# Squared features stored whole, and split into high and low parts only after they are loaded again

**Profiler page.** One profiled execution on the slowest core, in us unless ns is written; L12 is line 12 of the kernel. 1 busy time (PEld: TensorE's weight loads), 2 busy tenths in 40 slices (PEclk: granted clock), 3 DMA queues, 4 the chain that ended last, 5 costly groups with the idle time before them and its releaser, 6 DMA issues.

```text
span 3061.8 us, 40178 instructions
## 1 busy us (share of the span) xinstructions
PE 3032.2 (99%) x14420; PEld 2452.6 (80%) x14420; DVE 2046.7 (67%) x2932; ACT 1078.6 (35%) x2015; POOL 1834.0 (60%) x1630
## 2 busy tenths in 40 slices
PE   8999999999999999999999999999999999999999
PEld 7777888887888888778888887888888777788887
DVE  6656585666666855565666666667769988797223
ACT  4223255554223421233355553223431345302102
POOL 5632457776777646433557776777545544486574
PEclk9999999999999999999999999999999999999999
DMA  5112236778776221112146777875211000111112
GB/s 167 50 42 55 71 116 190 251 251 299 253 249 248 75 87 54 43 47 86 47 134 223 249 268 276 251 249 206 57 45 49 28 28 28 32 46 51 45 62 83
DMA packets 397397, 389.82 MB, mean 127 GB/s; under 512 B 69776, under 2 KB 305296, under 8 KB 390288
## 3 DMA queue, kind: packets, MB, share of 16 engines
q1 hardware_dynamic: 343072, 266.39, 28.3%
q10 hardware_dynamic: 54128, 120.87, 10.9%
HBM read 267.33 MB, written 116.72 MB: 125 GB/s over the span
## 4 chain that ended last, share of the span: by engine, by line
PE 95%; DVE 3%; DMA 2%; ACT 1%; issue 1%; POOL 0%; SPq 0%; DVEq 0%; ACTq 0%; POOLq 0%
PE ring L1601 14%; PE ring L1603 14%; PE ring L1602 14%; PE ring L1915 4%; PE ring L1917 4%; PE ring L1916 4%; PE ring L1882 4%; PE ring L1883 4%; PE ring L1884 4%; PE aux L1601 3%; PE aux L1602 3%; PE aux L1603 3%; PE aux L1917 2%; PE aux L1916 2%; PE aux L1915 2%; PE aux L1882 2%
## 5 line engine op out<-in xcount | busy, mean ns | idle before, releaser
L1308 POOL TENSOR_TENSOR w_hi<-w_raw,ones_r 128x512 fp32r<-128x512 f32 (+3 forms) x296 | 324.8, 1097 | 587.8 <-PE ring L1603 517.6
L1311 POOL TENSOR_TENSOR w_lo<-w_raw,w_hi 128x512 fp32r<-128x512 f32 (+3 forms) x296 | 382.0, 1290 | 23.2
L1601 PE MATMUL ring<-Q_hi,w_hi 128*128 128x512 f32 x752 | 300.6, 400 | 0.0
L1603 PE MATMUL ring<-Q_hi,w_lo 128*128 128x512 f32 x752 | 293.7, 391 | 0.0
L1602 PE MATMUL ring<-Q_lo,w_hi 128*128 128x512 f32 x752 | 293.4, 390 | 0.0
L1601 PE MATMUL ring<-P_hi,w_hi 128*128 128x512 f32 x656 | 268.6, 409 | 1.6 <-DVE P_lo L2754 1.2
L1603 PE MATMUL ring<-P_hi,w_lo 128*128 128x512 f32 x656 | 256.6, 391 | 0.0
L1602 PE MATMUL ring<-P_lo,w_hi 128*128 128x512 f32 x656 | 256.5, 391 | 0.0
L3258 DVE SCALAR_TENSOR_TENSOR conv_out<-conv_in,taps,conv_out 128x1021 f32<-128x1021 f32 (+29 forms) x120 | 187.8, 1612 | 0.2
L1601 PEld LDWEIGHTS ring<-Q_hi,w_hi 128*128 128x128 f32 x752 | 141.3, 188 | 53.7 <-issue 26.3
L1603 PEld LDWEIGHTS ring<-Q_hi,w_lo 128*128 128x128 f32 x752 | 141.3, 188 | 30.1
(11 more groups left out here) (506 smaller groups left out, 8606.2 us busy)
## 6 DMA issues: line engine op xcount, KB each, us to landing
hid_scratch<-stages SPq DMA_DIRECT2D x336, 256.0 KB, 3.0
w_raw<-in_w_in SPq DMA_DIRECT2D x84, 512.0 KB, 3.8
q_slot<-hid_scratch ACTq DMA_DIRECT2D x42, 1024.0 KB, 6.5
p_slot<-hid_scratch ACTq DMA_DIRECT2D x42, 1024.0 KB, 6.3
w_raw<-in_w_down SPq DMA_DIRECT2D x64, 512.0 KB, 5.4
w_raw<-in_w_up SPq DMA_DIRECT2D x36, 512.0 KB, 5.4
up_raw<-in_w_up SPq DMA_DIRECT2D x28, 512.0 KB, 6.0
p_slot<-first_scratch ACTq DMA_DIRECT2D x12, 1024.0 KB, 8.1
```

The lines of the kernel that those rows point to most:

```text
L1308: g.tensor_tensor(w_hi[:, slot, ks], w_raw[:, slot, ks], one.broadcast_to([P, width, P]), ALU.mult).then_inc(w_hi_ready, 1)
L1311: g.tensor_tensor(w_lo[:, slot, ks], w_raw[:, slot, ks], w_hi[:, slot, ks].bitcast(F32), ALU.subtract).then_inc(w_ready, 1)
L1601: t.matmul(o, wh, xh, start=first, stop=False)
L1603: return t.matmul(o, wl, xh, start=False, stop=last)
```

**Timings so far.**

| | before |
|---|---|
| median of three runs | 3062.24 us |
| the profiled execution | 3063.52 us, span 3061.8 us |
| TensorE busy | 3032.2 us (99%) |
| VectorE busy | 2046.7 us (67%) |
| ScalarE busy | 1078.6 us (35%) |
| GpSimd busy | 1834.0 us (60%) |
| moved by DMA | 389.82 MB |
| clock granted to TensorE | 0.998 of full speed |

**Task.**

```python
hn = rmsnorm(h, norm2[i])
h = h + jnp.square(jax.nn.relu(hn @ w_up[i])) @ w_down[i]      # 1024 -> 4096 -> 1024
```

**Change tried.** The squared features and their differences are stored and loaded as one float32 tile each, in the first plain block and in all 14 up pairs, and no high or low part is made in the up stage any more. The scratch has half the size; six stage buffers of one tile stand where there were three of high and low parts. The squares and differences are written to these stages and no longer back to PSUM. Each tile is loaded into the place of its low part and split there: the four tiles of the first block within the last up pair, those of the next block around the plain products (five there, two within the first down pair), all others within the down block ahead of their use, after the last addition of the pair that follows the load (tiles 0 and 1, then 2 and 3, then 4, 5 and 6; in the last block two and two). The final norm's gain loads also signal another semaphore.

```diff
-            a.activation(to, to, ACT.Square).then_inc(up_squared, 1)
-            act.wait_ge(up_squared, squared_half(l, h_) + 1)
             act.wait_ge(first_stored[h_ % 2], 16 * (UP * l + h_ // 2))
-            a.activation(stage[:, 0], to, ACT.Copy).then_inc(hid_high, 1)
+            a.activation(first_stage[h_ % 2][:], bank[4 + h_ % 2], ACT.Square).then_inc(up_squared, 1)
...
+def loaded_in(q, j):
+    return FIRST_TILES[2 * j:2 * j + 2] if q == LAST_BLOCK else ((0, 1), (2, 3), (4, 5, 6), ())[j] if q < LAST_BLOCK else ()
+
+
+def split_in(q, j):
+    return loaded_in(q, j - 1) if j else ()
...
-            to = hid(q, x)
-            if q == 1:
-                to, src = to[:, :, 1], src[:, :, 1]
-            act.dma_start(to.bitcast(F32), src).then_inc(pieces_loaded[piece_of(q, x)], 16)
+            act.dma_start(hid(q, x)[:, :, 1].bitcast(F32), src).then_inc(pieces_loaded[piece_of(q, x)], 16)
...
             for m in range(DOWNS):
                 d, j = divmod(m, UP)
                 if m + 1 < DOWNS:
                     high_weights(l, m + 1, 0)
                 copy_product(l, UPS + m)
+                if m == 0:
+                    for x in (5, 6):
+                        raise_tile(l, 1, x)
                 if m + 1 < DOWNS:
                     high_weights(l, m + 1, 1)
+                for x in split_in(d + 2, j):
+                    raise_tile(l, d + 2, x)
                 raise_h(l, [HN3_ORDER[i] for i in HN3_AFTER.get(m, ())])
-                tiles = FIRST_TILES if d + 2 == LAST_BLOCK else range(7)
-                for x in tiles[2 * j:2 * j + 2]:
+                for x in loaded_in(d + 2, j):
                     load_hid(l, d + 2, x)
...
+        def lower_tile(l, q, x):
+
+            tile = hid(q, x)
+            dve.wait_ge(hid_high, split_no(l, q, x) + 1)
+            v.tensor_tensor(tile[:, :, 1], tile[:, :, 1].bitcast(F32), tile[:, :, 0].bitcast(F32), ALU.subtract).then_inc(hid_ready, 1)
...
             pair_sum(l, n, U2)
+            if m == 0:
+                lower_tile(l, 1, 5)
             pair_sum(l, n, U4)
+            if m == 0:
+                lower_tile(l, 1, 6)
             pair_sum(l, n, C22)
...
             add(F21, 2 * j + 1, 0)
+            for x in split_in(d + 2, j):
+                lower_tile(l, d + 2, x)
             lower_h(l, early[-1:])
...
             add_plain(l, 0)
             sum_out(l, UPS - 1, T4)
-            lower_out(l, UPS - 1, B21)
-            add_plain(l, 1)
-            lower_out(l, UPS - 1, T4)
-            for i in range(2, 2 * UP):
+            for i in range(1, 4):
                 add_plain(l, i)
-                lower_tile(l, i - 2)
-            lower_tile(l, 6)
+            for i in range(4, 2 * UP):
+                lower_tile(l, 1, i - 4)
+                add_plain(l, i)
+            lower_tile(l, 1, 4)
```

More of the change, by code:

```diff
@@ L164, with split_no @@
 OUTS = (B22, B11, T1, T3, T2, B21, T4)
-RAW_PAIRS = 2
-OUT_COUNT = 2 * UP + len(OUTS) * (UPS - RAW_PAIRS) + 7
+SPLITS = 2 * 4 + len(OUTS) * (BLOCKS - 1)
 B12 = 7
+MADE = (B22, B11, B12, T1, T3, T2, B21, T4)
 SQUARED = (B22, B11, B12, B21)
 SUMMED = (T1, T3, T2, T4)
[L170 to L187, removed]
+STAGES = 6
+def split_no(l, q, x):
+    return SPLITS * l + (4 + len(OUTS) * (q - 1) if q else 0) + tile_at(q, x)
 def squared_half(l, h):
@@ L202, in stage_of, with stores_ahead @@
 def stage_of(n, x):
[L204 to L210, removed]
+    return (len(MADE) * n + MADE.index(x)) % STAGES
+def stores_ahead(l, n, x):
+    stored = [i % STAGES == stage_of(n, x) and MADE[i % len(MADE)] != B12 for i in range(len(MADE) * UPS)]
+    return l * sum(stored) + sum(stored[:len(MADE) * n + MADE.index(x)])
 COMBOS = len(PRODUCTS) * UPS
@@ L656, in two_blocks @@
     tx_lo = {t: place(f"tx_lo{t}", [P, UP, HALF], F32R, at=at_P + at[1] * TILE) for t, at in tx_at.items()}
-    stages = place("stages", [P, 2 * KC, 2, HALF], F32R, at=at_Q)
-    stage_hi, stage_lo = ([stages[:, KC * e + i, 1] for i in range(STAGES)] for e in range(2))
+    stages = place("stages", [P, 2 * KC, 2, HALF], at=at_Q)
+    stage = [stages[:, KC * (i % 2) + i // 2, 1] for i in range(STAGES)]
     sum_s1 = place("sum_s1", [P, UP, P], at=at_Q + 3 * TILE + 2048)
@@ L662, in two_blocks @@
     up_raw = [place(f"up_raw{i}", [P, KC, P], at=at) for i, at in enumerate((at_sumsq, at_spare))]
-    first_stage = [place(f"first_stage{i}", [P, 2, HALF], F32R, at=at) for i, at in enumerate((at_spare, at_sumsq))]
+    first_stage = [place(f"first_stage{i}", [P, HALF], at=at) for i, at in enumerate((at_spare, at_sumsq))]
     at_row1 = ((at_spare, at_spare + 2048), (q_piece(1, UP, 1), q_piece(1, UP + 1, 1)))
@@ L728, in up_value @@
     def up_value(n, x):
-        return stage_lo[stage_of(n, T3 if x == B12 else x)].bitcast(F32) if x in (B12, T1, B21) else up_banks[x]
+        return stage[stage_of(n, x)]
     x12, x_t3, x_t2 = bank[1:4]
@@ L740, in two_blocks @@
     stats_d = nc.dram_tensor("stats_scratch", (DEPTH, 2, S, GROUPS, 4), F32, kind="Internal").ap()
-    hid_d = nc.dram_tensor("hid_scratch", (DEPTH, BLOCKS - 1, 7, P, 2, 2, HALF), F32, kind="Internal").ap()
-    first_d = nc.dram_tensor("first_scratch", (DEPTH, 4, P, 2, 2, HALF), F32, kind="Internal").ap()
+    hid_d = nc.dram_tensor("hid_scratch", (DEPTH, BLOCKS - 1, 7, P, 2, HALF), F32, kind="Internal").ap()
+    first_d = nc.dram_tensor("first_scratch", (DEPTH, 4, P, 2, HALF), F32, kind="Internal").ap()
     rope_d = nc.dram_tensor("rope_scratch", (4, 8, S), F32, kind="Internal").ap()
@@ L797, in two_blocks @@
     hid_ready = sem("hid_ready")
-    whole_made = sem("whole_made")
     s_made = sem("s_made")
@@ L880, in two_blocks @@
     y_taken = sem("y_taken")
-    ln_loaded = sem("ln_loaded")
     y_stat_step = sem("y_stat_step")
@@ L970, in stage_empty @@
         engine.wait_ge(prod_done, prod_half(l, 2 * UP - 2) + 1)
-        if stage_uses(l, n, x):
-            engine.wait_ge(stage_stored[stage_of(n, x)], 32 * stage_uses(l, n, x))
+        if stores_ahead(l, n, x):
+            engine.wait_ge(stage_stored[stage_of(n, x)], 16 * stores_ahead(l, n, x))
     def weights_done(engine, g):
@@ L1129, in store_first @@
             r, hf = UP_HALVES[h]
-            sp.wait_ge(hid_ready, out_half(l, h) + 1)
-            sp.dma_start(first_d[l, 2 * (r // 2) + hf][:, r % 2], first_stage[h % 2][:].bitcast(F32)).then_inc(first_stored[h % 2], 16)
+            sp.wait_ge(up_squared, squared_half(l, h) + 1)
+            sp.dma_start(first_d[l, 2 * (r // 2) + hf][:, r % 2], first_stage[h % 2][:]).then_inc(first_stored[h % 2], 16)
         def store_out(l, n, x):
[L1135 to L1149, removed]
+            if x in SQUARED:
+                sp.wait_ge(up_squared, squared_no(l, n, x) + 1)
+            else:
+                sp.wait_ge(sums_made, summed_no(l, n, x) + 1)
+            sp.dma_start(hid_d[l, n // 2, x][:, n % 2], up_value(n, x)).then_inc(stage_stored[stage_of(n, x)], 16)
         def load_p(l, hf):
@@ L1263, in _ @@
         for dst, src in ((ln_gain, ln_g_2), (ln_shift, ln_b_2)):
-            sp.dma_start(dst[:], src.partition_broadcast(P).rearrange("p o d -> p (o d)")).then_inc(ln_loaded, 16)
+            sp.dma_start(dst[:], src.partition_broadcast(P).rearrange("p o d -> p (o d)")).then_inc(small_loaded, 16)
         for t in range(7):
@@ L1887, in hid_at_hand @@
         def hid_at_hand(l, q, x):
-            if q == 1:
-                pe.wait_ge(hid_ready, split_no(l, x) + 1)
-            else:
-                pe.wait_ge(pieces_loaded[piece_of(q, x)], 16 * pieces_by(l, q, x))
+            pe.wait_ge(hid_ready, split_no(l, q, x) + 1)
         def pair_down(l, m):
@@ L2364, in raise_first @@
                 raise_sums(l, 0, TX_ORDER)
-            to, stage = bank[4 + h_ % 2], first_stage[h_ % 2]
             act.wait_ge(drained, drain_half(l, h_) + 1)
-            a.activation(to, to, ACT.Square).then_inc(up_squared, 1)
-            act.wait_ge(up_squared, squared_half(l, h_) + 1)
             act.wait_ge(first_stored[h_ % 2], 16 * (UP * l + h_ // 2))
-            a.activation(stage[:, 0], to, ACT.Copy).then_inc(hid_high, 1)
+            a.activation(first_stage[h_ % 2][:], bank[4 + h_ % 2], ACT.Square).then_inc(up_squared, 1)
             if k:
@@ L2376, in square_out @@
             act.wait_ge(drained, drain_pair(l, n, {B22: F22, B11: C11, B12: F12, B21: F21}[x]) + 1)
-            if x in (B12, B21):
-                stage_empty(act, l, n, T3 if x == B12 else x)
+            if x == B21 or n:
+                act.wait_ge(sums_made, summed_no(l, n if x == B21 else n - 1, T2) + 1)
+            stage_empty(act, l, n, x)
             a.activation(up_value(n, x), up_banks[x], ACT.Square).then_inc(up_squared, 1)
[L2381 to L2394, removed]
         def raise_combo(l, c):
@@ L2447, in load_hid @@
                 act.wait_ge(up_low, COMBOS * (l + 1))
-                for y in (T2, B21, T4):
```

(75 more changed lines are left out.)

**Effect.** New time over old: 1.0039, so close to no change.

| | before | after |
|---|---|---|
| median | 3062.73 us (six runs) | 3075.03 us (six runs, 3071.51 to 3077.1) |
| ratio, 95% interval | | 1.0039 [1.0028, 1.005] |
| the profiled execution | | 3076.82 us, span 3075.1 us |
| TensorE busy | | 3035.8 us (99%) |
| VectorE busy | | 2107.0 us (69%) |

A forecast was written before the change was run, and what follows sets the result against it. TensorE, busy 99% of the span, was taken to set the end. Terms of -6, +10 and +7 us summed to +11 us, settled at +7 us: 3069 us, 8 times in 10 between 3053 and 3084 us.

The forecast's parts named there:

- three terms: Over two layers: -6 us at the hand-over, +10 us in six blocks per layer, +7 us in the last block.
- The work taken from the up products: Up stage: splits, copies and half the scratch traffic taken away are off the path, helping only at the hand-over.
- The hand-over from the plain down products to the paired ones: Plain to paired down products: 6 of 10 us of TensorE's waits for additions to h won, over both layers.
- A split costs about 1.6 us beside GpSimd: VectorE in the down pairs: 46 more splits per layer, each about 1.6 us, between 1.21 alone and 2.99 at worst.
- VectorE has 3.5 us before TensorE misses the second sum: Between down pairs: two splits (3.2 us) fit, three (4.8 us) lose 0.7 to 1.3 us per block, about 10 us.
- The last paired block loses 7 us: Last block: VectorE already full, four splits add about 6 us, perhaps 3.5 us reaching TensorE per layer, 7 us in all.
- The sum by these prices: Whole kernel: -6 + 10 + 7 = +11 us, settled at +7 us because a split may be nearer 1.21 us.
- The rival that was named: Splits of 1.21 us fit, last block absorbs four, hand-over nearly all won: 3054 us; faster by over 0.2% given 0.26.

**Why the prediction was right.**

It said slower, 3069 us with a range from 3053 to 3084 us, and 3075.03 us was measured against 3062.73 us before, a ratio of 1.0039 [1.0028, 1.005]. The mechanism that it gave for the loss is the one that the runs show; for the gain it saw half of it. Its three terms, one gain and two costs, were each too small, and that their sum came out near is in part luck.

The main cause is that the new splits of loaded tiles stand on VectorE ahead of a sum that TensorE waits for. (Of a split, VectorE has the subtraction that makes a tile's low part.) Behind the last additions of each of six middle blocks per layer three splits took 4.57 us. The next pair's second sum, without which the sixth of that pair's seven products cannot start, came 0.7 to 0.8 us too late, 12 times. In the last paired block, where VectorE had no idle time left, two waits of 1.4 and 2.8 us per layer followed. TensorE's waits for that sum went from 0.4 to 17.4 us. With the third split moved behind the second sum, no work changed, the 12 waits vanished and the kernel took 3065.62 us. With the last block's four subtractions nearly removed it took 3063.36 us. With both, it took 3053.59 us, against 3075.03 - 9.4 - 11.7 = 3053.9 us if the two add.

TensorE runs the same matmuls in the same order in both kernels, so the starts of the same matmuls in the two profiled executions show where the time went (us, first and second layer):

| stretch | before | after | difference, both layers |
|---|---|---|---|
| hand-over: first plain down product to first product of the second paired block | 68.56, 67.93 | 61.95, 61.94 | -12.6 |
| the next five paired blocks | 190.40, 190.40 | 195.75, 195.75 | +10.7 |
| the last paired block and the 24 matmuls behind it | 43.52, 43.52 | 50.77, 51.02 | +14.8 |

2.2 us of the last row are the sixth middle block's wait: with the last block's subtractions nearly removed, the stretch was still 1.09 us longer per layer. So the three terms are -12.6, +12.9 and +12.6 us, together +12.9 us, of the +13.3 us between these two executions.

Point by point:

- *The work taken from the up products, which stand ahead of the down products, is off the path.* Right, nearly. TensorE had no wait of note in that stage before, and the first plain down product began at 714.15 us in the profiled execution before and at 714.60 us after. The stage itself became shorter by 0.7 and 0.9 us in the two layers.
- *The hand-over from the plain down products to the paired ones wins 6 of the 10 us that TensorE waits there for additions to h, because additions now stand ahead of more splits.* Right in kind, half the size. The waits fell from 10.0 to 1.5 us, and the stretch became 12.6 us shorter. In the medians, with both costs taken away, the kernel was 10.65 us faster than before (3053.59 against 3064.24 us). The 10 us were taken as the most that there was to win, but the waits list shows only part of what TensorE loses: at 0.226 us per matmul the stretch's 264 need 59.7 us, and it took 68.56 and 67.93 us. The reason was half seen too. The new order put alone into the kernel before won nothing (3066.39 against 3064.24 us, ratio 1.0007 [0.9997, 1.0016]). The changed kernel with the old order put back kept 9.0 of the 12.6 us in its trace. So most of the gain is from storing whole. ScalarE then waits less for stages to be stored (17.0 us around the first hand-over before, 0.9 us after) and for the tiles to be loaded (6.8 and 1.3 us); which of these counts, no run shows. The granted clock is not needed for it: before, the second layer's hand-over ran at 0.61, 0.50 and 0.61 for three stretches of 4 us, by estimate at most 5.1 us (what each lacks to 1.00, times 4 us), but the first layer's ran at 1.00 and took as long.
- *A split costs about 1.6 us beside GpSimd.* Right: 1.53 us in the middle blocks, and 1.25 us when GpSimd's operations there were cut to 8 of 128 columns. The 12 waits vanished in that run too, and the kernel took 3060.91 us. The price had been read from a few rows of another stage (1.21 us alone, 2.99 us at worst), where the same two engines met.
- *VectorE has 3.5 us before TensorE misses the second sum: two splits fit, three do not, about 10 us lost in all.* Right, a little small. Three splits exceeded the 3.5 us by 4.57 - 3.5 = 1.07 us, and the middle blocks became 1.07 us longer each, 12.9 us for 12 of them. Moving the third split won 9.4 us, because it made the last block's waits longer. The two splits left in the place, together 2.89 us, did fit.
- *The last paired block loses 7 us, from four splits of about 6 us per layer.* This is the cost that was mis-sized: 12.6 us between the traces, 11.7 us in the medians when its subtractions were nearly removed. The four splits took 3.00 + 3.82 = 6.8 us in the first layer. The waits, 1.4 + 2.8 us per layer, are 8.4 us in two layers, and the granted clock was left out of the sum: behind the longer wait it stood at 0.62 and 0.95 for 4 us each in the first layer and at 0.78 and 0.80 in the second, by estimate 1.7 us per layer. It stood at 1.00 with the subtractions nearly removed.
- *The sum by these prices is +11 us, lowered to +7 us in case a split is cheaper.* The price was right as it stood, so the lowering moved the number away from the measured +12.3 us. The sum of +11 us came near because its misses nearly cancel: 6.6 us too little gain against 2.9 and 5.6 us too little cost. That is luck.

The rival that was named, splits of 1.21 us that just fit with nearly all of the hand-over won, gave 3054 us. With splits of 1.25 us, GpSimd cut short, the middle blocks' waits did go, but the last block did not absorb its four (3.2 us of waits per layer), and the kernel took 3060.91 us. That 3053.59 us was measured with the third split moved and most of the last block's subtractions left out does not bear out the rival: its number was met by another way.

What stays open: why the changed kernel with the old order around the plain products took 6.7 us more in the median, when the one execution that was traced was 2.6 us longer than the changed kernel's; and which part of storing whole lets ScalarE copy out the tiles' high parts sooner.

**What to carry to other kernels.**

When work is moved to an engine that has time on average, ask what stands next in that engine's queue and when it is due. Here VectorE was busy for 184.68 of 210 us with 5.4 us of TensorE's matmuls lost, and for 187.72 of 210 us with 0.7 us lost (925 matmuls against 928 before the change), when the third of three splits had merely been put behind the next sum. Price moved work where it will run, beside the engine that will read the same memory then. A wait costs more than the list of waits shows: 1.07 us here for one of 0.7 to 0.8 us. Compare the starts of the same instructions in both traces, and look at the granted clock behind the longer waits.

**What was not expected of the hardware.**

- Both engines pay when splits on VectorE meet GpSimd: the split went from 1.25 to 1.53 us on average, and GpSimd's sum of two SBUF tensors from 0.73 to 1.80 us, so that GpSimd's busy time in the same 210 us went from 158.63 to 191.37 us for the same weights. TensorE still waited only 0.9 us for GpSimd in the whole span.
- The granted clock did not fall after the waits of 0.7 to 0.8 us, one in each block, but it did fall, to 0.62 for 4 us, after one of 1.4 us and one of 2.8 us, about 12 us apart. At the second layer's hand-over of the kernel before it stood at 0.50, the 1.2 GHz level, after TensorE had been busy for 2.21 and 3.03 us of two stretches of 4 us. The length of a wait does not settle it in these traces: at the first layer's hand-over TensorE was busy for only 1.38, 2.50 and 1.50 us of three such stretches from 736 us on, and the clock stayed at 1.00. With GpSimd's operations cut short the longest wait was 2.8 us in both layers, and the clock fell to 0.71 and 0.86 behind it in the first and stayed at 1.00 in the second.

The rows of that hand-over, kernel before, second layer (columns as in the stretches above):

```profile
1860.00:1864.00 4.00, 2.21 (x11) 1.51 (x10) 3.78 (x4) 0.67 (x1) 2.18 (x3) 1.00 1.05 393
1864.00:1868.00 4.00, 3.03 (x9) 1.93 (x10) 3.58 (x4) 2.36 (x4) 2.75 (x3) 0.61 1.07 388
1868.00:1872.00 4.00, 3.46 (x9) 2.26 (x8) 4.00 (x5) 3.92 (x7) 1.28 (x1) 0.50 0.29 74
1872.00:1876.00 4.00, 4.00 (x13) 3.16 (x12) 3.36 (x4) 0.38 (x1) 4.00 (x3) 0.61 1.05 404
```
